# RWKV recurrence on compact 64x64 matrices in the diagonal quarters of TensorE

**Profile.** How to read it: one execution, slowest core, us unless ns; L and a number is a source line. 1 busy time by engine, 2 the same in 40 slices (tenths; PEclk the granted TensorE clock), 3 DMA queues, 4 the chain that set the end, 5 groups by cost and what they waited for, 6 DMA issues and landing times. The chain is left out here.

```text
span 5021.5 us, 41665 instructions
## 1 busy us (share of the span) xinstructions
PE 4698.6 (94%) x15424; PEld 2357.5 (47%) x15424; DVE 2767.1 (55%) x3877; ACT 960.3 (19%) x1447; POOL 398.8 (8%) x270
## 2 busy tenths in 40 slices
PE   8999888999999899999987989998999999999998
PEld 3444443444444344443653434445888734344443
DVE  7656664835545632334534564564555466776677
ACT  1003331200000000333322030223333402111111
POOL 1006411000000000001310010000000000000001
PEclk9999999999999999999998999997999989999999
DMA  3221203211112122112123022333222120111111
GB/s 106 86 87 59 88 34 117 76 42 42 42 50 76 53 87 92 42 53 82 59 100 110 34 97 94 133 135 99 52 52 49 55 79 30 46 36 48 42 42 59
DMA packets 180414, 347.20 MB, mean 69 GB/s; under 512 B 94319, under 2 KB 95615, under 8 KB 179960
## 3 DMA queue, kind: packets, MB, share of 16 engines
q1 hardware_dynamic: 166520, 305.11, 18.3%
q0 software_dynamic: 7936, 28.97, 1.6%
q10 hardware_dynamic: 5760, 10.49, 0.5%
HBM read 254.16 MB, written 90.34 MB: 69 GB/s over the span
## 5 line engine op out<-in xcount | busy, mean ns | idle before, releaser
L172 PE MATMUL mlp_bank<-mlp_u,mlp_s 128*128 128x512 f32 x808 | 355.3, 595 | 0.0
L172 PE MATMUL p_bank<-p_t,p_s 128*128 128x512 f32 x672 | 296.5, 597 | 5.4 <-DVEq L1019 5.4
L172 PE MATMUL mlp_bank<-mlp_x,mlp_s 128*128 128x512 f32 x576 | 258.9, 592 | 0.0
L172 PEld LDWEIGHTS mlp_bank<-mlp_u,mlp_s 128*128 128x128 f32 x808 | 154.7, 192 | 196.4 <-issue 191.9
L277 ACT ACTIVATE mlp_p<-mlp_bank 128x512 f32<-128x512 f32 x70 | 41.4, 591 | 937.1 <-PE mlp_bank L172 898.4
L172 PEld LDWEIGHTS p_bank<-p_t,p_s 128*128 128x128 f32 x672 | 128.5, 192 | 168.7 <-issue 167.3
L287 DVE TENSOR_TENSOR mlp_sum_u<-mlp_bank,mlp_p 128x512 f32<-128x512 f32 x70 | 48.4, 692 | 283.4 <-PE mlp_bank L172 268.5
L172 PEld LDWEIGHTS mlp_bank<-mlp_x,mlp_s 128*128 128x128 f32 x576 | 109.4, 190 | 137.8 <-issue 133.7
L172 PE MATMUL mlp_bank<-stream_x,mlp_s 128*128 128x512 f32 x336 | 151.0, 592 | 0.0
L277 ACT ACTIVATE p_p<-p_bank 128x512 f32<-128x512 f32 x30 | 17.9, 597 | 672.1 <-PE p_bank L172 598.5
L732 ACT ACTIVATE mlp_cv<-mlp_raw,mlp_taps 128x1024 f32<-128x1024 f32 x44 | 54.6, 1240 | 438.1 <-DVEq L747 438.1
(11 more groups left out here) (768 smaller groups left out, 9180.1 us busy)
## 6 DMA issues: line engine op xcount, KB each, us to landing
mlp_w<-in_w_up SPq DMA_DIRECT2D x38, 512.0 KB
proj<-p_ev SPq DMA_DIRECT2D x38, 512.0 KB, 3.3
first_w<-in_w_in SPq DMA_DIRECT2D x24, 512.0 KB, 4.8
hgnx_merge_g<-proj SPq DMA_DIRECT2D x8, 1536.0 KB, 7.4
tail_mlp_w<-in_w_up SPq DMA_DIRECT2D x22, 512.0 KB, 4.4
p_w<-in_w_out SPq DMA_DIRECT2D x16, 512.0 KB, 3.9
mid_mlp_w<-in_w_up SPq DMA_DIRECT2D x16, 512.0 KB, 4.3
mid_mlp_w<-in_w_down SPq DMA_DIRECT2D x16, 512.0 KB, 4.7
```

The source lines that it names most:

```text
L172: mm = nc.tensor.matmul(self.bank[product - 1][:, :], lhs[:, p, :], rhs(name, p), start=p == 0, stop=p == kp - 1)
```

**Old kernel.**

| what | value |
|---|---|
| time, median of 3 runs | 5023.23 us |
| the runs | 5028.56, 5022.13, 5023.23 us |
| the profiled execution: span of its records | 5021.5 us |
| PE busy, whole span | 4698.6 us (94%) |
| DVE busy, whole span | 2767.1 us (55%) |
| ACT busy, whole span | 960.3 us (19%) |
| mean granted TensorE clock | 0.966 of full speed |
| DMA | 347.20 MB, 180414 packets |

**Task.**

```python
def wkv7_scan(r, w, k, v, a, b):
    """S_t = S_{t-1} (diag(w_t) + a_t^T b_t) + v_t^T k_t ;  y_t = S_t r_t   (S: [value, key])."""
    ...
    def step(S, inp):
        r_t, w_t, k_t, v_t, a_t, b_t = inp
        sa = jnp.einsum('bhvk,bhk->bhv', S, a_t)
        S = S * w_t[:, :, None, :] + sa[..., None] * b_t[:, :, None, :] + v_t[..., None] * k_t[:, :, None, :]
        y = jnp.einsum('bhvk,bhk->bhv', S, r_t)
        return S, y
    ...
```

**Change tried.** Each head's matrices are kept as plain 64x64 blocks: the first head of a pair on partitions 0 to 63, the second on 64 to 127, side by side over four pairs. Every product becomes two, one per head, from its half of the partitions to the same half of the PSUM bank, that is, in two diagonal quarters of the array. The tiles, evictions and masks have 64 columns per pair instead of 128. The three matrices that are transposed ("flips") are loaded with heads 0 to 3 on partitions 0 to 63 and heads 4 to 7 on 64 to 127, so that one 128x128 transpose turns four heads and a job has two instead of four. Loads into block diagonals and the memsets of their zeros go, `bt` is loaded once instead of twice and `at` likewise, and the weights by which jobs are interleaved are set anew. The core of the diff:

```diff
@@ -3565,9 +3565,11 @@
             return 2 + 6 * job[2]
         if kind in ("exp", "weigh"):
             return 0
-        if kind in ("turn", "values") or kind in RW_FLIPS:
+        if kind in ("turn", "values"):
             return 5
-        return {"z": 16, "s": 16, "y": 24}.get(kind, 8)
+        if kind in RW_FLIPS:
+            return 3
+        return {"z": 8, "s": 8, "y": 12, "n_mrb": 8, "mak_mrk": 8}.get(kind, 4)
 
     a, b = rwkv_jobs(), fox_jobs()
@@ -3587,66 +3589,57 @@
 class MixAhead:
...
-        self.LB = {n: [square("big") for _ in range(2)] for n in self.still}
...
+        self.BT = [square() for _ in range(2)]
+        self.LB = {n: [square() for _ in range(2)] for n in ("kt", *self.flipped)}
+        self.AR = [piece(NP * P).rearrange("p (g a c) -> p g a c", a=2, c=CK) for _ in range(4)]
...
+        self.crossed = {n: src[n].rearrange("(e k d) (c t) -> c e d k t", e=2, k=NP, t=CK) for n in self.flipped}
...
-    def halves(self, sp, dst, n, c, sem):
-        for h in range(2):
-            e = slice(h * CK, (h + 1) * CK)
-            sp.dma_start(dst[e, :, e], self.view[n][c, e]).then_inc(sem, 16)
-
     def load_open(self, sp, c):
         sem = self.open_in[c % 4]
         sp.dma_start(self.BT[c % 2], self.view["bt"][c]).then_inc(sem, 16)
-        self.halves(sp, self.AT[c % 4], "at", c, sem)
-        self.halves(sp, self.LB["bt"][c % 2], "bt", c, sem)
         for a, n in enumerate(("at", "rt")):
             sp.dma_start(self.AR[c % 4][:, :, a, :], self.view[n][c]).then_inc(sem, 16)
 
     def load_blocks(self, sp, c):
-        for n in ("kt", "v", "bh", "kh"):
-            self.halves(sp, self.LB[n][c % 2], n, c, self.blocks_in[c % 2])
+        sem = self.blocks_in[c % 2]
+        sp.dma_start(self.LB["kt"][c % 2], self.view["kt"][c]).then_inc(sem, 16)
+        for n in self.flipped:
+            for e in range(2):
+                sp.dma_start(self.LB[n][c % 2][e * CK:(e + 1) * CK, :, :], self.crossed[n][c, e]).then_inc(sem, 16)
 
...
     def zero(self, nc, pool):
-        for x in (*self.AT, *(x for n in self.still for x in self.LB[n])):
-            nc.gpsimd.memset(x, 0.0)
         nc.gpsimd.memset(self.state[0], 0.0).then_inc(self.zeroed, 1)
...
-        sp.wait_ge(self.zeroed, 1)
...
+        LB, BT, AR = first.LB, first.BT, first.AR
...
-        BD = [{n: r.sb(f"bd_{n}{s}", [P, NP, P]) for n in
+        BD = [{n: r.sb(f"bd_{n}{s}", [P, NP, CK]) for n in
                ("md", "nd", "mo", "p1", "n2", "m2", "p4", "h", "mak", "vn", "bhn", "khn")} for s in range(2)]
...
-        SOLVE = {n: r.sb(f"solve_{n}", [P, NP, P]) for n in ("z", "w", "x1", "x2")}
+        SOLVE = {n: r.sb(f"solve_{n}", [P, NP, CK]) for n in ("z", "w", "x1", "x2")}
...
         def wide_mask(n):
-            return wide[:, n, :].rearrange("p (g a c) -> p g a c", g=1, a=2).broadcast_to([P, NP, 2, CK])
+            return wide[:, n, :].rearrange("p (g c) -> p g c", g=1).broadcast_to([P, NP, CK])
...
                     for g in range(NP):
                         for n, (lhsT, rhs) in enumerate(pairs):
-                            cols = rhs[:, g].rearrange("p a c -> p (a c)") if len(rhs.shape) == 4 else rhs[:, g, :]
-                            mm = nc.tensor.matmul(of(job)[:, g, 0:cols.shape[1]], lhsT[:, g, :], cols,
-                                                  start=n == 0, stop=n == len(pairs) - 1)
+                            for h in range(2):
+                                e = slice(h * CK, (h + 1) * CK)
+                                cols = rhs[e, g].rearrange("p a c -> p (a c)") if len(rhs.shape) == 4 else rhs[e, g, :]
+                                mm = nc.tensor.matmul(of(job)[e, g, 0:cols.shape[1]], lhsT[e, g, :], cols,
+                                                      start=n == 0, stop=n == len(pairs) - 1)
                     mm.then_inc(made[job[0]], 1)
 
                 def flip(job, x):
-                    for g in range(NP):
-                        mm = nc.tensor.transpose(of(job)[:, g, :], x[:, g, :], ident[:, :])
+                    for q in range(NP // 2):
+                        mm = nc.tensor.transpose(of(job)[:, q, :], x[:, 2 * q:2 * q + 2, :].rearrange("p s t -> p (s t)"),
+                                                 ident[:, :])
                     mm.then_inc(made[job[0]], 1)
...
-                    b, l, at, ar = BD[s], {n: LB[n][s] for n in still}, AT[c % 4], AR[c % 4]
+                    b, l, ar = BD[s], {n: LB[n][s] for n in LB}, AR[c % 4]
+                    at = ar[:, :, 0, :]
...
-                        pe.wait_ge(open_in[c % 4], 16 * 7 * (c // 4 + 1))
+                        pe.wait_ge(open_in[c % 4], 16 * 3 * (c // 4 + 1))
...
-                        product(job, (l["bt"], ar))
+                        product(job, (BT[s], ar))
...
-                        pe.wait_ge(blocks_in[s], 16 * 8 * (c // 2 + 1))
+                        pe.wait_ge(blocks_in[s], 16 * 7 * (c // 2 + 1))
...
+                    if name in RW_FLIPS:
                         act.wait_ge(made[name], c + 1)
-                        nc.scalar.activation(BD[c % 2][name][:, :, :], of(job)[:, :, :], ACT.Copy).then_inc(kept[name], 1)
+                        to = BD[c % 2][name][:, :, :].rearrange("p (e q) c -> p q e c", e=2)
+                        of_flip = of(job)[:, 0:NP // 2, :].rearrange("p q (e c) -> p q e c", e=2)
+                        nc.scalar.activation(to, of_flip, ACT.Copy).then_inc(kept[name], 1)
...
                     s, b = c % 2, BD[c % 2]
 
                     def masked(x, n, half):
-                        return nc.vector.tensor_tensor(four(b[x]), twice(of(job)[:, :, half * CK:(half + 1) * CK]),
-                                                       wide_mask(n), ALU.mult)
+                        return nc.vector.tensor_tensor(b[x][:, :, :], of(job)[:, :, half * CK:(half + 1) * CK], wide_mask(n),
+                                                       ALU.mult)
...
                         dve.wait_ge(kept["nd"], c + 1)
-                        nc.vector.tensor_tensor(b["p1"][:, :, :], b["nd"][:, :, :], eye(), ALU.add).then_inc(kept["p1"], 1)
...
-                        nc.vector.tensor_tensor(b[name][:, :, :], of(job)[:, :, :], b[last][:, :, :], ALU.add)\
+                        nc.vector.tensor_tensor(b[name][:, :, :], of(job)[:, :, 0:CK], b[last][:, :, :], ALU.add)\
...
                                                 ALU.mult).then_inc(decay_ready, 1)
                     elif name in ("x1", "x2", "sa"):
...
     c["chunk_mask"] = np.tile(np.triu(one((CK, CK))), (2, 1))
-    kinds = [lower * within, lower * (1 - within), (lower * within).T, lower.T]
-    c["chunk_wide"] = np.stack([np.kron(eye(2), m) for m in kinds], axis=1)
+    kinds = [lower * within, lower * (1 - within), (lower * within).T, lower.T, eye(CK)]
```

More of the change, by code:

```diff
@@ L3587, with __init__, piece, square @@
 class MixAhead:
-    def __init__(self, r, src, v, masks_in, wide_in, causal_in, big, mid, small):
+    def __init__(self, r, src, v, masks_in, wide_in, causal_in, room):
         NP = RH // 2
[L3592 to L3603, removed]
-        self.LB = {n: [square("big") for _ in range(2)] for n in self.still}
[L3605 to L3609, removed]
+        self.src, self.flipped = src, ("v", "bh", "kh")
+        room, used = room[:, :, :].rearrange("p k t -> p (k t)"), [0]
+        def piece(n):
+            used[0] += n
+            return room[:, used[0] - n:used[0]]
+        def square():
+            return piece(NP * CK).rearrange("p (g c) -> p g c", c=CK)
+        self.BT = [square() for _ in range(2)]
+        self.LB = {n: [square() for _ in range(2)] for n in ("kt", *self.flipped)}
+        self.AR = [piece(NP * P).rearrange("p (g a c) -> p g a c", a=2, c=CK) for _ in range(4)]
+        self.VT = piece(T)
+        self.state = [square() for _ in range(2)]
+        self.decayed = square()
@@ L3610, in __init__ @@
         self.dc, self.masks, self.wide, self.causal = (r.sb("dc", [P, NP, NCK]), r.sb("masks", [P, CK]),
-                                                       r.sb("wide", [P, 4, P]), r.sb("causal", [P, P]))
+                                                       r.sb("wide", [P, 5, CK]), r.sb("causal", [P, P]))
         self.consts = ((self.masks[:, :], masks_in), (self.wide[:, :, :], wide_in), (self.causal[:, :], causal_in),
                        (self.dc[:, :, :], src["dc"].rearrange("(g p) c -> p g c", p=P)))
-        self.view = {n: src[n].rearrange("(g p) (c t) -> c p g t", p=P, t=CK) for n in ("at", *self.still, "rt")}
+        self.view = {n: src[n].rearrange("(g p) (c t) -> c p g t", p=P, t=CK) for n in ("at", "bt", "kt", "rt")}
@@ L3667, in rwkv_and_fox @@
     with Stage(nc, "mix") as r:
-        still, LB, AT, BT, AR = first.still, first.LB, first.AT, first.BT, first.AR
+        LB, BT, AR = first.LB, first.BT, first.AR
         dc, masks, wide, causal, VT = first.dc, first.masks, first.wide, first.causal, first.VT
```

(31 more changed lines are left out.)

**Outcome.** The edit saved 2.2% of the run time.

The changed kernel takes 4913.83 us (median of 4 runs, 4912.09 to 4917.51) against 5025.06 us; the ratio is 0.9781, 95% interval 0.9767 to 0.9795: 111 us less. The span of the profiled execution is 4910.3 us, against 5021.5.

The account below looks back on a forecast made before the run. TensorE was taken to bound the stage; 7.4 us saved per chunk, 118 us over 16 chunks, less 10 to 25 us given back, left about 4920 us from 5025.06, range 4855 to 4995.

Parts of the forecast that it names:

- the forecast's way to the slower side: Recurrence products: diagonal-quarter records cost no less than 0.062 us, each term 0.99 instead of 0.89 us; about 5050 us; slower chance 0.07.
- row halves: Trace before the change: 32 records on 64 rows with 128 columns take 1.98 us, 0.062 us each, against 0.111.
- That TensorE bounds the stage: Stage from 3455 to 3988 us: TensorE busy 519.78 of 533.00 us, so what its products lose comes off the end.
- That narrower columns alone give nothing: Recurrence products: the full-array weight load sets 0.111 us a record, so gain must come from two quarters working at once.
- The rate of a quarter record: 21 terms with half the columns and weights: 0.035 us a record, 0.56 us a term, 6.9 us saved per chunk.
- The two wide ones: Two terms per chunk with 128 moving columns: 0.062 us a record, 0.99 us each, 0.2 us lost.
- The flips: Transposes go from 12 records to 6 per chunk at about 0.11 us each: 0.66 us saved per chunk.
- What is given back: Serial solve and attention softmax: a shorter queue hides less of the waits, giving back 10 to 25 us.

**Why the prediction was right, and where it was not.**

In this part a term is one set of products for all eight heads: 8 records in TensorE's queue before, 16 after. A chunk has 23 terms, after the change two with 128 moving columns ("wide") and 21 with 64 ("narrow"), and there are 16 chunks.

The main cause is that the two diagonal quarters work at once. In the changed kernel four quarter records pass in 0.117 us, in an order that uses one quarter after the other only two; with that order alone changed the kernel took 5009.06 us instead of 4913.83, so that 95 of the 111 us were gone although 1176 of the 2924 overlapped starts (within 30 ns of the one before) were left. At 0.058 us a record a term of 16 would take 0.93 us, more than the 0.89 us of its 8 full-array records: without the overlap the smaller products would save nothing. An estimate from the same run, all 2924 overlaps at 95 us for 1748, gives about 5073 us, so the forecast's way to the slower side (about 5050 us, had a quarter record kept the 0.062 us of row halves) hung on this overlap. The Trainium skill, "TensorEngine Tiling (Array Packing)", section "Key Properties", says that different tiles can load weights and multiply in parallel; this trace agrees, where a record in the other quarter starts about 6 ns after the one before.

- That TensorE bounds the stage, so that what its products lose comes off the end: right. Its busy time on the products and flips (transposes) fell by 134 us and the stage by 106.4.
- That narrower columns alone give nothing, and the gain must come from two quarters: right for the reason given. One after the other, they are no faster than the full array. The prediction took all 21 narrow terms to have had 128 moving columns before; four of them had 64 already, which changes nothing in the sum, since the full array takes 0.111 us a record for either.
- The rate of a quarter record, taken as 0.035 us: mis-sized, it is 0.029. A term takes 0.47 instead of 0.56 us, which makes the 21 narrow terms worth about 8.9 us a chunk and not 6.9. The two wide ones, taken at 0.99 us, cost 0.97 with the way to the full array in it (3648.75 to 3649.72 in the trace of the changed kernel), so about 0.85 to 0.9 by themselves, as much as before.
- The flips: 11 us forecast, 9 measured (16.2 to 7.0 us).
- What is given back: 10 to 25 us were forecast, for waits in the solve and the softmax. This step failed in its cause. With the measured rates a chunk should save 8.9 us in the narrow terms and 0.66 in the flips, 9.5 us, or 152 us in all; 106.4 came, so some 46 us went back. TensorE's waits in the stage rose by 3 us only (14.0 to 17.1). Going from quarters to the full array and back was not in the sum at all, and it accounts for nearly all of the 46 us. It happens 173 times; some 28 of these return trips go to the attention's output products, which were as slow to enter and leave before the change, so about 145 are new. The runs with added switches put a return trip at 0.29 to 0.33 us: 42 to 48 us.
- The changed kernel's own trace says the same, place by place (medians of the starts): 0.149 us from the last quarter record to the first full one, where the next quarter pair would start after 0.052; 0.165 from that to the second transpose instead of 0.109 (about 0.10 us more where attention scores follow); 0.202 back to quarters instead of 0.109; and 0.107 over the first two quarter pairs instead of 0.059. Over all new trips that is about 45 us, an estimate from these medians; most of the 9 us by which the attention's own records slowed (6.7 us) is the second of these places. That the existing switches cost this was not tested by taking them away. The Trainium skill, "TensorEngine Tiling (Array Packing)", section "Key Properties", states that changing the tiling mode drains TensorE; the runs agree in that every such change costs time, and give the price.
- The sign was there before the change: on the row halves, 32 records in 1.98 us, every pair takes 0.112 us except that 0.21 us pass after the first pair and after the last (2419.80 to 2421.78 in the trace of the kernel before).
- The two errors nearly cancelled, by luck: the saving was put 34 us too low (118 against 152) and what goes back about 30 us too low (some 15 against 46). So 4920 us came near the measured 4913.83 for reasons that were only half right.
- Other parts of the change explain little: with the evictions as wide as before the stage took 10.2 us more, and with the former interleaving weights the kernel took 4909.92 us, the same as with the new ones. The smaller loads were not put back alone, but TensorE does not wait for a DMA in this stage before or after.

**What to carry to other kernels.**

In this kernel two small products in separate diagonal quarters paid only as neighbours in TensorE's queue, so alternate the quarters record by record, and read the distance between starts, not the duration of a record (0.22 us here), to see the overlap. Count how often the queue goes between quarters and the full array, and price each return trip from a trace; here about 0.3 us apiece took back nearly a third of what the change should have brought (some 45 of 152 us).

**What was not expected of the hardware.**

- A return trip between 64x64 quarters and the full array costs about 0.3 us. It shows on both sides and inside: 0.15 us from the last quarter record to the first full one, 0.16 from that to the next (0.11 elsewhere), 0.20 back to quarters, and 0.05 more between the first two quarter pairs (trace of the changed kernel).
- Even with all products of one quarter ahead of all of the other in each job, 1176 of 5714 starts were within 30 ns of the one before: the second quarter starts while the first still has records ahead of it.
- A record with 64x64 weights and 64 moving columns advances its own quarter by 0.058 us, half of the 0.11 us of a 128x128 one with either 64 or 128 moving columns. With 128 moving columns the quarter takes 0.109 us too, so there the moving columns count.
